# Attention values taken with the values stationary, two heads in the column halves of one bank

## What was changed

The values become the stationary operand and the turned probabilities move, so that the result is feature by token at once. Two heads go to the lower and the upper 64 partitions of one bank, and are multiplied in one slot of two. The row sums can then no longer be applied by partition: their reciprocals are spread to 64 columns per head, turned once for all heads by four transposes, copied to `r_turned`, and multiplied in. The first three pairs of heads and the last pair go through the multiply and the split separately (`EARLY_AND_LAST`).

```diff
@@ ScalarE
-                        act.wait_ge(oa_ready, u - 2)
+                        act.wait_ge(oa_ready, (u - 1) // 2)
                     A(prT[1 - u % 2][:, :], probs_ps, ACT.Copy).then_inc(prT_made, 1)
+                if u == ATTENTION_SLOTS - 1:
+                    act.wait_ge(r_ready, 1)
+                    A(r_turned[:, :, :], by_head(pair_a[:, half_of(0)]), ACT.Copy).then_inc(r_turned_made, 1)
...
-            ahead.to(FIRST_LATE - 1)
-            act.wait_ge(yT_ready, 2)
-            A(yT[0][0][:, :, :], by_head(pair_a[:, half_of(0)]), ACT.Copy).then_inc(yT_hi, 1)
+            for n, some in enumerate(EARLY_AND_LAST):
+                act.wait_ge(ya_made, n + 1)
+                A(yT[0][0][:, some, :], ya_sb[:, some, :], ACT.Copy).then_inc(ya_hi, 1)
+                if n == 0:
+                    ahead.to(FIRST_LATE - 1)
@@ VectorE
+            def attended(n):
+                some = EARLY_AND_LAST[n]
+                dve.wait_ge(oa_ready, some.stop)
+                TTs(ya_sb[:, some, :], ya_ps[some.start][:, some, :], r_turned[:, some, :], ALU.mult).then_inc(ya_made, 1)
+            def attended_lo(n):
+                some = EARLY_AND_LAST[n]
+                dve.wait_ge(ya_hi, n + 1)
+                TTs(yT[0][1][:, some, :], ya_sb[:, some, :], yT[0][0][:, some, :].bitcast(f32), ALU.subtract).then_inc(ya_lo, 1)
...
+                if u == A_HEADS:
+                    dve.wait_ge(pr_made, A_HEADS)
+                    V.reciprocal(r_sum[:, :], row_sum[:, :])
+                    dve.drain()
+                    V.tensor_copy(r_wide[:, :, :], r_sum[:, :].unsqueeze(2).to_broadcast([P, A_HEADS, A_DIM])
+                                  ).then_inc(r_wide_made, 1)
                 if u == ATTENTION_SLOTS - 1:
+                    dve.wait_ge(r_turned_made, 1)
+                    attended(0)
                     gated_b(0)
-                if u >= 2:
-                    v = u - 2
-                    dve.wait_ge(oa_ready, v + 1)
-                    V.reciprocal(r_sum[:, u % 2:u % 2 + 1], row_sum[:, v % 4:v % 4 + 1])
-                    dve.drain()
-                    TS(y_tok[0][:, v * A_DIM:(v + 1) * A_DIM], value_ps, r_sum[:, u % 2:u % 2 + 1], None,
-                       ALU.mult).then_inc(ya_made, 1)
+                    attended_lo(0)
...
             ahead.to(FIRST_LATE - 1)
-            dve.wait_ge(yT_hi, 2)
-            TTs(yT[0][1][:, :, :], by_head(pair_a[:, half_of(0)]), yT[0][0][:, :, :].bitcast(f32), ALU.subtract
-                ).then_inc(yT_lo, 1)
+            attended(1)
+            attended_lo(1)
             gated_b(1)
@@ TensorE
                 if u == A_HEADS + 1:
+                    pe.wait_ge(r_wide_made, 1)
+                    turn_half(pair_a[:, half_of(0)], r_wide[:, :, :].rearrange("p h d -> p (h d)"), r_ready)
                     pe.wait_ge(yT_lo, 1)
                     emptied(pe, len(JOBS) - 1)
                     stream(("branch_b", 0), yT[1], acc[0][:, :])
+                if u >= 3 and u % 2:
+                    pair = (u - 3) // 2
+                    pe.wait_ge(prT_made, 2 * pair + 2)
+                    if pair == 0:
+                        pe.wait_ge(o_made, 1)
+                    if pair == PAIRS - 1:
+                        pe.wait_ge(r_turned_made, 1)
+                    for n in range(5):
+                        for rows, h in ((LOWER, 2 * pair), (UPPER, 2 * pair + 1)):
+                            last = mm(ya_ps[pair][rows, pair, :], va_tok[:, n, h * A_DIM:(h + 1) * A_DIM], prT[h % 2][:, tile_of(n)],
+                                      start=(n == 0), stop=(n == 4))
+                    last.then_inc(oa_ready, 1)
...
-                if u >= 2:
-                    v = u - 2
-                    pe.wait_ge(prT_made, v + 1)
-                    if v == 0:
-                        pe.wait_ge(o_made, 1)
-                    else:
-                        pe.wait_ge(ya_made, v)
-                    for n in range(5):
-                        last = mm(value_ps, prT[v % 2][:, tile_of(n)],
-                                  va_tok[:, n, v * A_DIM:(v + 1) * A_DIM], start=(n == 0), stop=(n == 4))
-                    last.then_inc(oa_ready, 1)
-
-
-            stream(("branch_b", 1), yT[1], acc[1][:, :], 0, 2)
-            pe.wait_ge(ya_made, A_HEADS)
-            turn_half(pair_a[:, half_of(0)], y_tok[0], yT_ready)
-            stream(("branch_b", 1), yT[1], acc[1][:, :], 2)
-            pe.wait_ge(yT_lo, 2)
-            stream(("branch_a", 0), yT[0], one[0][:, :])
+            stream(("branch_b", 1), yT[1], acc[1][:, :])
+            pe.wait_ge(ya_lo, 1)
+            stream(("branch_a", 0), yT[0], one[0][:, :], 0, PAIRS - 1)
+            pe.wait_ge(ya_lo, 2)
+            stream(("branch_a", 0), yT[0], one[0][:, :], PAIRS - 1)
             stream(("branch_a", 1), yT[0], one[1][:, :], 0, 2)
```

More of the change, by code:

```diff
@@ L453, in hybrid_block @@
         prT = [at("prT0", [P, WINDOW], f32, 118 * K + 2560), at("prT1", [P, WINDOW], f32, 114 * K)]
-        y_tok = [at(f"y_tok{n}", [P, BANK], f32, (124 + 2 * n) * K) for n in range(2)]
+        r_wide = at("r_wide", [P, A_HEADS, A_DIM], f32, 124 * K)
+        yb_tok = at("yb_tok", [P, BANK], f32, 126 * K)
+        ya_sb, r_turned = at("ya_sb", [P, PAIRS, P], f32, 156 * K), at("r_turned", [P, PAIRS, P], f32, 158 * K)
         yT = [[at(f"yT{b}{n}", [P, 4, P], f32r, (4 * b + 2 * n) * K) for n in range(2)] for b in range(2)]
@@ L486, in hybrid_block @@
         rate, ssq, ln_q, rq, gam_q, sso, ln_o, ro = (tiny(n, 4) for n in "rate ssq ln_q rq gam_q sso ln_o ro".split())
-        nmax, row_sum, r_sum = tiny("nmax", 2), tiny("row_sum", 4), tiny("r_sum", 2)
+        nmax, row_sum, r_sum = tiny("nmax", 2), tiny("row_sum", A_HEADS), tiny("r_sum", A_HEADS)
         rstd_cols, half_own = tiny("rstd_cols", TILES), tiny("half_own", 8)
@@ L543, in hybrid_block @@
         score_ps = [six[:, 0:3 * BANK].rearrange("p (m n i) -> p n m i", n=2, i=P)[:, n] for n in range(2)]
-        value_ps, probs_ps = one[1][:, 0:A_DIM], six[:, 3 * BANK:3 * BANK + WINDOW]
+        probs_ps = six[:, 3 * BANK:3 * BANK + WINDOW]
+        ya_ps = [by_head(one[1])] * (PAIRS - 1) + [by_head(pair_a[:, 0:BANK])]
         SCORE_ORDER = ((0, 0, 0), (1, 2, 0), (0, 1, 0), (1, 4, 0), (0, 2, 1), (1, 0, 2), (0, 3, 0), (1, 1, 0), (0, 4, 2), (1, 3, 4))
@@ L586, in hybrid_block @@
             "even_scored odd_scored max_made pr_made prT_ready prT_made oa_ready ya_made")
+        r_wide_made, r_ready, r_turned_made, ya_hi, ya_lo = sems("r_wide_made r_ready r_turned_made ya_hi ya_lo")
         yT_ready, yT_hi, yT_lo, merged_made, mT_ready, mT_hi, mT_lo = sems(
@@ L667, in hybrid_block @@
         LOWER, UPPER = slice(0, 64), slice(64, P)
+        EARLY_AND_LAST = (slice(0, PAIRS - 1), slice(PAIRS - 1, PAIRS))
         block = ctx.enter_context(nc.Block())
@@ L925, in _ @@
                     A(pr[u % 2][:, :], sc[u % 2][:, :], ACT.Exp, bias=nmax[:, u % 2:u % 2 + 1], scale=-1.0,
-                      accum_out=row_sum[:, u % 4:u % 4 + 1]).then_inc(pr_made, 1)
+                      accum_out=row_sum[:, u:u + 1]).then_inc(pr_made, 1)
                 if u == A_HEADS - 1:
@@ L1287, in _ @@
                     dve.drain()
-                    STT(y_tok[1][:, :], o_sb[:, :, :].rearrange("p h n -> p (h n)"), 0.5, z_sb[:, :], ALU.mult, ALU.mult
+                    STT(yb_tok[:, :], o_sb[:, :, :].rearrange("p h n -> p (h n)"), 0.5, z_sb[:, :], ALU.mult, ALU.mult
                         ).then_inc(yb_made, 1)
@@ L1649, in _ @@
                     pe.wait_ge(max_made, A_HEADS)
-                    turn_half(pair_a[:, half_of(1)], y_tok[1], yT_ready)
+                    turn_half(pair_a[:, half_of(1)], yb_tok, yT_ready)
                 for j, i in PIECES[ATTENTION0 + u]:
```

## The computation

```
scores = q @ k^T + bias            # per head: 128 queries x 640 keys
probs  = softmax(scores)           # row sum over the 640 keys
y_a    = probs @ v                 # per head: 128 queries x 64 features
merged = sigmoid(gate_a) * (y_a @ Wa) + sigmoid(gate_b) * (y_b @ Wb)
x      = x + merged @ w_out        # then the feed-forward block and the rest
```

## Baseline

| what | value |
|---|---|
| time, median of 3 runs | 464.56 us (463.65 to 465.22) |
| profiled execution, its own time | 464.9 us |
| its span on the slowest core | 463.1 us (cores 456.0 to 463.1) |
| TensorE busy | 429.6 us (93%) |
| VectorE busy | 338.6 us (73%) |
| ScalarE busy | 269.2 us (58%) |
| DMA, mean over the span | 187 GB/s |
| attention slots | about 271 to 309 us of the span |
| 272 to 280 us: TensorE, VectorE, ScalarE busy, granted clock | 8.00, 6.50, 8.00 of 8 us, 1.00 |
| 280 to 288 us | 8.00, 5.08, 6.51, 1.00 |
| 288 to 296 us | 7.34, 6.04, 5.73, 1.00 |
| 296 to 304 us | 7.67, 3.42, 4.86, 1.00 |
| 304 to 312 us | 7.32, 6.99, 4.88, 1.00 |

### Profiler output for the unedited kernel

How to read it: one execution, slowest core, us unless ns; L and a number is a source line. 1 busy time by engine, 2 the same in 40 slices (tenths; PEclk the granted TensorE clock), 3 DMA queues, 4 the chain that set the end, 5 groups by cost and what they waited for, 6 DMA issues and landing times.

```text
span 463.1 us, 7562 instructions; the slowest of 8 cores (456.0 to 463.1 us)
## 1 busy us (share of the span) xinstructions
PE 429.6 (93%) x2885; PEld 371.2 (80%) x2885; DVE 338.6 (73%) x526; ACT 269.2 (58%) x461; POOL 23.2 (5%) x52
## 2 busy tenths in 40 slices
PE   5999999999999599999998999988898999998892
PEld 2779999999988499999997778876676888886681
DVE  2935987678898841639668687577988999878873
ACT  3943685962122244421326797763787968667486
POOL 1000100421000062000000000000000000000000
PEclk9799999999999969999999999999999999999887
DMA  6973571220115141243342999669999999999911
GB/s 191 329 165 119 103 173 47 69 57 13 47 45 181 47 136 50 90 139 128 111 149 82 295 334 349 191 192 319 305 295 290 314 338 341 315 324 339 333 76 45
DMA packets 24228, 86.45 MB, mean 187 GB/s; under 512 B 2784, under 2 KB 3072, under 8 KB 23808
## 3 DMA queue, kind: packets, MB, share of 16 engines
q1 hardware_dynamic: 21312, 76.38, 51.2%
q10 hardware_dynamic: 2096, 6.96, 5.3%
q0 software_dynamic: 784, 2.62, 3.0%
HBM read 84.89 MB, written 0.54 MB: 184 GB/s over the span
## 4 chain that ended last, share of the span: by engine, by line
PE 59%; DVE 19%; DMA 8%; ACT 6%; DVEq 3%; issue 3%; ACTq 1%; SPq 0%
PE acc L1412 12%; PE acc L1636 12%; DMA raw<-blocks 7%; PE six L1412 5%; PE six L1471 4%; PE six L1636 4%; DVE w L607 4%; PE acc L1401 3%; DVE kvb L1070 3%; PE acc L1408 3%; DVE Y L1210 2%; DVE solved L1207 2%; PE six L1676 2%; DMA x_sb<-x_t 2%; PE six L1534 2%
## 5 line engine op out<-in xcount | busy, mean ns | idle before, releaser
L607 DVE TENSOR_TENSOR w<-raw,w 128x1024 fp32r<-128x1024 f32 x60 | 71.8, 1222 | 15.8 <-ACT w L603 12.6
L603 ACT ACTIVATE w<-raw 128x1024 fp32r<-128x1024 f32 x60 | 61.8, 1056 | 31.1 <-DMA raw<-blocks 18.3
L607 DVE TENSOR_TENSOR wl<-raw,wl 128x1024 fp32r<-128x1024 f32 x54 | 63.8, 1221 | 5.0 <-ACT wl L603 4.9
L1412 PE MATMUL acc<-h_new,w 128*128 128x320 f32 x376 | 63.9, 320 | 0.0
L1412 PEld LDWEIGHTS acc<-h_new,w 128*128 128x128 f32 x376 | 58.0, 194 | 0.1
L603 ACT ACTIVATE wl<-raw 128x1024 fp32r<-128x1024 f32 x54 | 54.4, 1057 | 6.1 <-DMA raw<-blocks 5.9
L1636 PE MATMUL acc<-wl,hT 128*128 128x512 f32 x204 | 49.6, 393 | 0.4 <-DVE wl L607 0.3
L1636 PEld LDWEIGHTS acc<-wl,hT 128*128 128x128 f32 x204 | 37.8, 188 | 9.6 <-issue 0.7
L749 ACT ACT_TABLE_LOAD x19 | 24.4, 1283 | 15.9 <-PE six L1524 6.1
L1070 DVE SCALAR_TENSOR_TENSOR kvb<-convin,params,kvb 128x1024 f32<-128x1024 f32 x24 | 30.8, 1285 | 1.8
L1412 PE MATMUL six<-h_new,w 128*128 128x320 f32 x184 | 29.5, 311 | 0.0
(11 more groups left out here) (252 smaller groups left out, 760.9 us busy)
## 6 DMA issues: line engine op xcount, KB each, us to landing
raw<-blocks SPq DMA_DIRECT2D x130, 512.0 KB, 10.1
x_sb<-x_t SPq DMA_DIRECT2D x8, 512.0 KB, 11.0
raw_own<-blocks SPq DMA_DIRECT2D x6, 512.0 KB, 4.6
bias<-bias ACTq DMA_DIRECT2D x4, 640.0 KB, 7.7
aT_all<-masks ACTq DMA_DIRECT2D x1, 2048.0 KB, 17.2
aT_all<-gc_rows POOLq DMA_DIRECT2D x1, 2048.0 KB, 17.0
gains<-gains ACTq DMA_DIRECT2D x1, 1536.0 KB, 13.5
Lc<-aT_all POOLq DMA_DIRECT2D x16, 32.0 KB, 2.0
```

The costliest lines, as they stand in the source:

```text
L603: nc.scalar.activation(w_part(n, 0), raw_block(n), ACT.Copy).then_inc(hi_made, 1)
L607: nc.vector.tensor_tensor(w_part(n, 1), raw_block(n), w_part(n, 0).bitcast(f32), ALU.subtract).then_inc(lo_made, 1)
L1412: last = mm(bank_of(j)[:, :job.width], w_part(n, a)[:, part * P:(part + 1) * P], h, start=(first and a + b == 0), stop=(end and a == 1))
```

## Measured

New time over old: 0.9909, so faster.

| | before | changed |
|---|---|---|
| time, median | 464.56 us (463.65 to 465.22) | 460.37 us (458.76 to 461.0), 5 runs |
| profiled execution, its own time | 464.9 us | 460.4 us |
| its span on the slowest core | 463.1 us | 458.6 us (cores 452.1 to 458.6) |
| TensorE, VectorE, ScalarE busy | 429.6, 338.6, 269.2 us | 425.8, 336.9, 269.1 us |

The ratio is 0.9909, with a 95% interval of 0.9881 to 0.9938: 4.2 us, between 2.9 and 5.5. Where some executions ran in a slower state of the chip, the ratios leave them out, while the medians and ranges of times take them in.

A forecast was written before the change was run, and what follows sets the result against it. It took TensorE as the limit through the attention slots. 4.0 + 0.8 + 0.3 - 0.6 = 4.5 us saved, taking 464.6 to 460.1 us, range 457.3 to 463.2.

The forecast's parts named there:

- four terms: Predicted changes in us: 4.0 for value products, 0.8 in the tail, 0.3 at the last maximum, minus 0.6 for ScalarE.
- the saving by the products: Attention slots: the 80 value records fall from 9.8 to 5.2 to 6.4 us on TensorE, counted as 4.0 us saved.
- that in the tail: Branch A's first matmul waits 1.4 us for the low half of the turned values; 0.8 us of saving was counted.
- a delay that did not come on top: Early attention slots: ScalarE, busy 8.0 of 8 us, would be met by a faster TensorE; 0.6 us taken off.
- A value record costs 65 to 80 ns instead of 122: Value products on TensorE: neighbouring records in different column halves overlap; without any overlap the 80 would stay near 9.8 us.
- the turn of the row sums costs what the turn of the values did: Tail: the turn of the values goes and the turn of the row sums comes, counted as zero.
- The wait for the last maximum shrinks by 0.3 us: VectorE no longer stands waiting for each product, so this 0.7 us wait should shrink; 0.3 us counted.
- The late loads move with the shift: Late feed-forward stage: weight loads, 15 us in one piece, start when earlier work frees buffers, so they move along.

## Looking back

### Why the prediction was right

The forecast was 460.1 us, from four terms. The time was 460.37 us against 464.56 before (ratio 0.9909, interval 0.9881 to 0.9938). The main cause is that value products of two heads in the two column halves overlap on TensorE, in stretches where TensorE sets the pace: a pair of heads holds the chain of waits for 1.24 us where two single heads held it for 2.12. The second is that branch A no longer waits for the low half of its operand, 1.4 us before. The overlap was forecast rightly, in cause and in size. That the total came within 0.3 us is luck: the saving by the products was taken 1.5 us too high, that in the tail 0.8 us too low, and 0.6 us was taken off for a delay that did not come on top, so that the errors nearly cancelled.

- **A value record costs 65 to 80 ns instead of 122, because neighbouring column halves overlap: right.** The 80 records are 5.3 us busy (66 ns each) instead of 9.8. They start in twos, 5 to 8 ns apart, every 109 ns, where single records started 112 ns apart before. With only the order changed, so that the halves run one after the other, they started 109 ns apart but for the place where the halves meet, were 8.1 us busy, a pair held the path for 1.95 us instead of 1.24, and the kernel took 462.37 us. The Trainium skill, "TensorEngine Tiling (Array Packing)", section "Key Properties", says that different tiles can load weights and multiply in parallel, and its section "Theoretical Speedup" allows up to 2x for a dimension of 64 or less. The trace agrees: two records take the 109 ns of one, and alternating instead of grouping was worth 1.95/1.24 = 1.57x for a whole pair.
- **The products save 4.0 us of time: too much.** Busy time was taken for path. On the path the eight heads' products would cost 1.06 us each and the four pairs cost 1.24 each, 3.5 us less. And of that, head 6's 1.06 us bought nothing: it lay where TensorE had to wait anyway, while ScalarE copied the probabilities of head 7 and only then emptied the last gate bank, which branch B's first matmul needs. With the products of heads 2 and 6 cut to a fifth in the kernel before, the distance from the last transposes to branch B stayed at 1.97 us. So the saving was 2.5 us, not 4.0: 2.7 for heads 0 to 5, less 0.2 because the last pair costs 1.24 where head 7's product alone cost 1.07.
- **The tail saves 0.8 us, and the turn of the row sums costs what the turn of the values did: both too pessimistic.** The wait of 1.4 us before branch A went altogether: VectorE finished its three weight splits at 308.2 us and the last pair's low half at 309.1, while TensorE, which began branch A at 307.6 us, had nine other matmuls to do before the three that need it. The turn of the values, 0.4 us on the path, went too, since the turn of the row sums (0.44 us) fell into the wait before branch B. Less 0.2 us for the longer last product that is 1.6 us, and the distance from branch B's to branch A's first matmul fell from 8.67 to 7.03 us. With all pairs multiplied and split late that distance was 9.0 us again and the kernel took 462.39 us (ratio 0.9968).
- **The wait for the last maximum shrinks by 0.3 us: right**, from 0.7 to 0.3.
- **ScalarE, busy all the time early in the slots, gives back 0.6 us there: wrong place.** No wait of TensorE for ScalarE appeared in the slots ahead of branch B. ScalarE held TensorE up at the last gate bank, where it swallowed the 1.06 us of head 6 counted above; the turn of the row sums used 0.44 of that, and the idle time grew from 0.4 to 1.0 us. That this growth is again 0.6 us is chance. With the gate bank emptied before the copy for head 7 the idle time fell to 0.25 us and the kernel took 459.07 us (ratio 0.9871). The intervals of the two ratios overlap; the 0.7 us is read from the trace.
- **The late loads move with the shift: right.** The long stretch of weight loads in the chain is 15.2 us against 15.0 and starts at 395.7 instead of 401.1 us.

The account: 2.7 in the slots and 0.4 at the maximum make 3.1 of the 3.2 us measured there. In the tail, 1.4 for the wait and 0.4 for the turn less 0.2 make the 1.6 measured. Of these 4.8 us 4.7 are left at the merge; the profiled spans differ by 4.5 us and the medians by 4.2. The difference of 0.5 us between merge and medians lies within the interval, and its cause is open.

### What to carry to other kernels

When an f32 matmul has only 64 output columns per head, as here, make that operand the stationary one and issue two heads alternately into the two column halves. The alternation is what pays: issued half by half, a pair took 1.95 us instead of 1.24. Before counting a saved matmul, follow the chain to the next wait: one that ends because of another engine's order swallows what is saved ahead of it, and a new piece of work can hide there for nothing. Split the last, late operand from the early ones, so that only its own matmuls wait for it.

### What the runs showed of the hardware

- Records with 128-column f32 weights and 64 moving columns started 112 ns apart (1.06 us of path for ten), and records with 64-column weights and 128 moving columns, all in one column half, 109 ns apart. In alternating halves two records started 5 to 8 ns apart, and the next two 109 ns after them (1.24 us of path for twenty). With ten records for one half and then ten for the other, only some four of each overlapped, where the halves meet (1.95 us for twenty).
- An idle time of 1.8 us before branch A was followed, on six of eight cores, by the granted clock's fall to the 1.2 GHz level, which made twelve matmuls 1.5 us longer (4.60 on core 5 against 3.06 on core 0, where it did not fall); on two cores, with the same idle time, it stayed at 1.00. After the 1.4 us of idle time in the kernel before it stayed at 1.00 on all cores. I had not expected a wait of this length to cost more than itself.
- Idle time that the profile puts down to "issue" was a wait for another engine: 0.73 of 0.98 us went when ScalarE's order was changed, and both before and after the change it ended 0.1 us after ScalarE's copy out of the bank.
